# Mixer prologue moved into slots of the in projection, in a hybrid conv, delta-rule and RG-LRU decoder step

### What does this kernel compute?

```python
def hybrid_layer(l, x, c_act, ...):
    mod = (c_act @ p['w_ada'][l] + p['b_ada'][l])[:, None, :]
    sh1, sc1, g1, sh2, sc2, g2 = jnp.split(mod, 6, axis=-1)
    h = rmsnorm(x, p['norm1'][l]) * (1 + sc1) + sh1
    proj = h @ p['w_in'][l]
    a_val, a_gate, qkv, z, b_raw, a_raw, lru_x, lru_g = jnp.split(proj, ...)
    u = a_val * jax.nn.sigmoid(a_gate)
    u, new_conv_a = causal_dwconv(u, s_conv_a, p['conv_a_w'][l])          # 31 taps, 256 channels
    y_a = jax.nn.silu(layernorm(u + p['conv_a_b'][l], ...))
    qkv_c, new_qkv = causal_dwconv(qkv, s_qkv, p['conv_qkv_w'][l])        # 4 taps, 1536 channels
    q, k, v = split(silu(qkv_c)); q = l2norm(q) * 128 ** -0.5; k = l2norm(k)
    beta = jax.nn.sigmoid(b_raw); g = -jnp.exp(a_log) * jax.nn.softplus(a_raw + dt_bias)
    o, new_delta = gated_delta_chunked(q, k, v, g, beta, s_delta)         # triangular inverse per chunk
    y_b = rmsnorm(o, p['gdn_norm'][l]) * jax.nn.silu(z)
    xc, new_conv_lru = causal_dwconv(lru_x, s_conv_lru, p['conv_lru_w'][l])  # 4 taps, 256 channels
    hs, new_lru = rg_lru(xc + p['conv_lru_b'][l], s_lru, ...)
    y_c = rmsnorm(hs * jax.nn.gelu(lru_g), p['lru_norm'][l])
    x = x + g1 * (jnp.concatenate([y_a, y_b, y_c], axis=-1) @ p['w_out'][l])
    h = rmsnorm(x, p['norm2'][l]) * (1 + sc2) + sh2
    f = swiglu(h, ...) if l % 2 == 0 else moe_ffn(h, ...)                 # layer 1: top 2 of 8 experts
    return x + g2 * f, new states
```

### What does the change do?

- The in projection's tiles come in the order lru_x, lru_g, a_val, a_gate, qkv. Its loop is written out, and after each tile p, PE and ACT have a slot p (`beside`, `beside_act`) in which a piece of the prologue stands: b and a (0, 1), LRU gates (2 to 5), cumulative gates (6), sums for y_c (10), sums for the layer norm (15, 16), L2 norms (17 to 19). SiLU of q, k, v goes into ACT's slots 15 to 19.
- Columns b and a: the padded weights (128x32, built by Pool) are the stationary side, in four column groups; ACT copies the rows, PE turns them back.
- L2 norms: ACT squares four heads at once; PE sums them in four column groups, ACT copies, PE turns.
- DVE's order: LRU convolutions, gates, LRU chain, GLU, long convolution (main taps only), y_c between its two tiles, four short convolutions, the layer norm's subtraction, four more, its root, the last four, then the modulation.
- The long convolution's sample taps go to Pool (a product into TMP and a sum per tap), ahead of its copies of the q, k, v states. Slot 15 of PE waits for them (`conv_s`).
- ACT applies tanh and GELU while it copies a tile out.
- All adaLN groups of layer 0 (12) and layer 1 (8) stand in the projection at places listed in ADA_POS, one buffer.
- The four z tiles stand between the chunk preparations, in banks 3 and 4, and the first waits for the modulation that empties bank 4. Their SiLU goes, tile by tile, between ACT's copies in the inversion.
- The fills of moe_in and moe_out become 60 writes of 512 KB, one behind each weight load of the dense FFN.
- y_a and y_c stay in XA and XL; the out projection reads them there. Buffers are renamed accordingly.

```diff
+ADA_POS = ((0, 1, 3, 5, 6, 8, 10, 11, 13, 15, 16, 18), (0, 2, 5, 7, 10, 12, 15, 17))
+TILES = tuple(range(LRU_X, QKV)) + tuple(range(LRU_X)) + tuple(range(QKV, M_IN))
...
+                for p in range(M_CONV):
+                    w_load(io["w_in"][l, TILES[p + RING]], f0, p + RING, f0 + p + 1)
+                    if p in ADA_POS[l][:-1]:
+                        ada_load(AG * g, 0, g)
+                        g += 1
-                if l == 0:
-                    for dram in (xs_d, ys_d):
-                        pads = dram.rearrange("(a p) d -> p a d", p=P)
-                        sp.dma_start(pads, CO[:, 0:D].unsqueeze(1).broadcast_to([P, ROUNDS * TOT // P, D])).then_inc(S["xs_filled"], 16)
...
                             fill3(src, w, g, g - 2 if g > 2 else None)
+                            dram, a = (xs_d, ys_d)[g % 2], g // 2
+                            sp.dma_start(dram[a * P:(a + 1) * P, :], CO[:, 0:D]).then_inc(S["xs_filled"], 16)
...
+        def beside(pe, l, p):
+            if p == 0:
+                for k in range(KD):
+                    for n in range(4):
+                        mm(PB[5][n * Q:(n + 1) * Q, 0:P], WABP[:, k, :], hT[:, k, n * P:(n + 1) * P], ..., tile_position=(0, n * Q))
+                for k in range(KD):
+                    end = mm(PB[5][0:Q, P:P + TS], WABP[:, k, :], hT[:, k, TP:T], ..., tile_position=(0, 0))
...
+            if p in (15, 16):
+                for c in range(2):
+                    if p == 15:
+                        pe.wait_ge(S["yc_sqrt"], 2 * (l + 1))
                         pe.wait_ge(S["conv_a"], 2 * l + c + 1)
+                        pe.wait_ge(S["conv_s"], 2 * l + c + 1)
...
+            def squares_summed(i):
+                for bank, half in ((PB[5], slice(0, HN)), (PB[6], slice(HN, T))):
+                    for hh in range(H):
+                        end = mm(bank[hh * Q:(hh + 1) * Q, 0:HN], ONES[:, 0:Q], LSQ[:, hh, half], ..., tile_position=(0, hh * Q))
...
-            for n in GROUPS[0]:
+            for i, n in enumerate(GROUPS[0]):
                 decays_and_k(n)
+                z_tile(i)
                 kk_and_v(n)
                 kq(n)
+            z_tile(3)
...
+            conv_l(0)
...
+            conv_l(1)
...
+            conv_a(0)
+            dve.wait_ge(S["yc_sqrt"], 2 * (l + 1))
...
+            conv_a(1)
+            for i in range(4):
+                conv_q(i)
+            dve.wait_ge(S["ln_sum"], 2 * l + 1)
...
+                def conv(dst, src, width, w, bias):
+                    for k in range(width):
...
+                            then(pool.tensor_scalar(pv_s(TMP[:, 0, :]), tap(k), w[:, k:k + 1], None, ALU.mult))
+                            a = pool.tensor_tensor(d, d, pv_s(TMP[:, 0, :]), ALU.add)
```

More of the change, by code:

```diff
@@ L200, in build @@
         ROW = [PB[7 - b][:, 0:P] for b in range(2)]
-        MID_ROW = [PB[2 - 2 * b][:, 0:P] for b in range(2)]
+        ZB = PB[3], PB[4]
         PM, PS = [PB[0], PB[2]], [PB[1], PB[3]]
@@ L359, in _ @@
                 ada_load(AG * ADA0[l], 0, ADA0[l] - (1 if l == 0 else 0))
[L360 to L373, removed]
-                if l == 0:
-                    for dram in (xs_d, ys_d):
-                        pads = dram.rearrange("(a p) d -> p a d", p=P)
-                        sp.dma_start(pads, CO[:, 0:D].unsqueeze(1).broadcast_to([P, ROUNDS * TOT // P, D])).then_inc(S["xs_filled"], 16)
+                g = ADA0[l] + 1
+                for p in range(M_CONV):
[3 more added lines that the diff above has]
+                        g += 1
                 stream(lambda j, s: io["w_out"][l, j * 4 + s], FILL["out", l], KD, 4)
@@ L543, in decays_and_k, with mixer_pe @@
+        def mixer_pe(pe, l, z_tile, out_begun):
+            mm = pe.matmul
+            for b in range(2):
+                pe.wait_ge(free_m[b], TILE["z", l] // 2)
+                pe.wait_ge(free_s[b], TILE["z", l] // 2)
+            pe.wait_ge(S["small_exp2"], 6 * (l + 1))
+            pe.wait_ge(S["q_silu"], 12 * l + 2 * H)
             def decays_and_k(n):
@@ new lines, in out_part, with in_projection @@
+                    end = mm(PS[s][:, 0:HN], w, mixed(k)[:, HN:T], start=(k == OTHER[0]), stop=(k == DELTA[-1]))
+                return end
+            def in_projection(l):
+                f0, t0 = FILL["in", l], TILE["in", l]
+                g, pending = ADA0[l], None
+                for p in range(M_CONV):
+                    wait_landed(pe, f0, p, 0)
+                    if t0 + p >= 2:
+                        wait_free(p % 2, (t0 + p) // 2)
+                    tile_mms(slot_of(f0, p), p % 2)
+                    if pending is not None:
+                        ada_turn(pe, pending % 2, pending + 1, slice((pending - ADA0[l]) * AG * G9, (pending - ADA0[l] + 1) * AG * G9))
+                        pending = None
+                    if p in ADA_POS[l]:
+                        wait_ada(pe, g)
+                        ada_mms(pe, 0, ROW[0])
+                        pending = g
+                        g += 1
+                    beside(pe, l, p)
@@ L1011, in rnd, with out_projection @@
+            def out_projection(l):
+                f0, t0 = FILL["out", l], TILE["out", l]
+                for s in range(2):
+                    out_part(l, s, DELTA).then_inc(S["w_used"], 1)
+                for s in range(2, 4):
+                    wait_landed(pe, f0, s, 0)
+                    wait_free(s % 2, (t0 + s) // 2)
+                    tile_mms(slot_of(f0, s), s % 2, mixed)
+                with pe.Fori(1, KD // 4) as j:
                     for s in range(4):
                         wait_landed(pe, f0, s, j)
-                        if not (peeled and t0 + s < 2):
-                            wait_free(s % 2, j * 2 + (t0 + s) // 2)
@@ L1023, in gemm @@
-                if t0 == 0:
-                    rnd(0, True)
-                if stage == "out":
-                    for s in range(2):
-                        out_part(l, s, DELTA).then_inc(S["w_used"], 1)
-                    for s in range(2, 4):
-                        wait_landed(pe, f0, s, 0)
-                        wait_free(s % 2, (t0 + s) // 2)
-                        tile_mms(slot_of(f0, s), s % 2)
-                with pe.Fori(1 if t0 == 0 or stage == "out" else 0, nt // 4) as j:
-                    rnd(j, False)
+                        wait_free(s % 2, j * 2 + (t0 + s) // 2)
@@ new lines, in rows @@
+            def rows(i):
+                act.wait_ge(S["l2_pe"], 4 * l + 2 * i + 1)
+                fn(SQ[:, i, 0:HN], PB[5][:, 0:HN], ACT.Copy)
+                fn(SQ[:, i, HN:T], PB[6][:, 0:HN], ACT.Copy).then_inc(S["l2_sq"], 1)
+            if p == 15:
+                for i in range(3):
+                    silu_of(i)
+                for c in range(2):
+                    act.wait_ge(S["ln_sub"], 2 * l + c + 1)
+                    fn(SQ[:, c, :], XA[:, c, :], ACT.Square).then_inc(S["ln_sq"], 1)
@@ new lines, in beside_act @@
+            if p == 16:
+                act.wait_ge(S["ln_sum"], 2 * l + 2)
+                act.wait_ge(S["yc_ready"], 2 * (l + 1))
+                fn(RS[:, 0:HN], PB[5][:, 0:HN], ACT.Sqrt, scale=1.0 / 256, bias=EPSC[:, 0:1]).then_inc(S["ln_mean"], 1)
+                fn(RS[:, HN:T], PB[6][:, 0:HN], ACT.Sqrt, scale=1.0 / 256, bias=EPSC[:, 0:1]).then_inc(S["ln_mean"], 1)
+                silu_of(3)
+                squares(0)
+                silu_of(4)
+                silu_of(5)
+            if p == 17:
+                rows(0)
+                silu_of(6)
+                silu_of(7)
+                squares(1)
```

569 lines of the change are left out of this document (287 added, 282 removed).

### Where does the old version spend its time?

How to read it: one execution, slowest core, us unless ns; L and a number is a source line. 1 busy time by engine, 2 the same in 40 slices (tenths; PEclk the granted TensorE clock), 3 DMA queues, 4 the chain that set the end, 5 groups by cost and what they waited for, 6 DMA issues and landing times.

```text
span 2206.7 us, 40967 instructions
## 1 busy us (share of the span) xinstructions
PE 1955.1 (89%) x16296; PEld 1706.3 (77%) x16296; DVE 995.3 (45%) x1902; ACT 690.8 (31%) x1426; POOL 130.0 (6%) x202
## 2 busy tenths in 40 slices
PE   4999985789799999997999878996499999999993
PEld 3777774687699999996778666874389989989782
DVE  3297353341433323332696643413362844727534
ACT  2111334330422112212102343303352644626432
POOL 1000001110000000001000011100100000000001
PEclk8999886769899999998999967697699999999995
DMA  8455269202222222222431200010767859769673
GB/s 300 163 177 175 105 248 419 98 3 81 77 83 91 85 68 86 91 72 96 148 132 63 77 2 3 36 48 1 271 203 245 306 181 327 270 229 325 189 253 129
DMA packets 87083, 328.45 MB, mean 149 GB/s; under 512 B 9666, under 2 KB 10274, under 8 KB 85634
## 3 DMA queue, kind: packets, MB, share of 16 engines
q1 hardware_dynamic: 78850, 295.17, 38.6%
q0 software_dynamic: 5120, 20.43, 2.5%
q10 hardware_dynamic: 2944, 10.49, 1.4%
HBM read 276.59 MB, written 49.46 MB: 148 GB/s over the span
## 4 chain that ended last, share of the span: by engine, by line
PE 84%; DVE 6%; ACT 3%; issue 3%; DMA 2%; POOL 1%; SPq 0%; ACTq 0%; DVEq 0%; POOLq 0%
PE PB L987 10%; PE PB L988 10%; PE PB L804 9%; PE PB L806 9%; PE PB L805 9%; PE PB L942 7%; PE PB L939 6%; PE PB L940 3%; PE PB L445 2%; PE PB L533 1%; PE PB L681 1%; PE PB L1055 1%; PE PB L980 1%; PE PB L697 1%; PE PB L981 1%
## 5 line engine op out<-in xcount | busy, mean ns | idle before, releaser
L987 PE MATMUL PB<-hT,ring 128*128 128x288 f32 x960 | 318.0, 413 | 19.3 <-DVE hT L2105 12.2
L988 PE MATMUL PB<-hT,ring 128*128 128x288 f32 x960 | 313.3, 408 | 0.0
L987 PEld LDWEIGHTS PB<-hT,ring 128*128 128x128 f32 x960 | 181.7, 192 | 71.0 <-issue 16.3
L804 PE MATMUL PB<-HH,VH 128*128 128x288 f32 x704 | 209.6, 298 | 17.6 <-DVE HL L1859 15.9
L988 PEld LDWEIGHTS PB<-hT,ring 128*128 128x128 f32 x960 | 184.2, 192 | 51.6
L939 PE MATMUL PB<-XX,UH 128*128 128x512 f32 (+3 forms) x704 | 211.7, 368 | 1.5 <-DVEq L1951 1.5
L805 PE MATMUL PB<-HL,VH 128*128 128x288 f32 x704 | 208.7, 296 | 0.0
L806 PE MATMUL PB<-HH,VL 128*128 128x288 f32 x704 | 208.0, 295 | 0.0
L940 PE MATMUL PB<-XX,UL 128*128 128x256 f32 (+3 forms) x704 | 180.8, 257 | 0.0
L804 PEld LDWEIGHTS PB<-HH,VH 128*128 128x128 f32 x704 | 133.0, 189 | 18.2 <-issue 18.2
L939 PEld LDWEIGHTS PB<-XX,UH 128*128 128x128 f32 x704 | 132.1, 188 | 11.9 <-DVEq L1951 1.7
(11 more groups left out here) (459 smaller groups left out, 3516.7 us busy)
## 6 DMA issues: line engine op xcount, KB each, us to landing
SS<-in_w_ada SPq DMA_DIRECT2D x88, 512.0 KB, 5.6
ring<-in_moe_gu SPq DMA_DIRECT2D x88, 512.0 KB, 4.5
RX<-in_moe_gu SPq DMA_DIRECT2D x88, 512.0 KB, 4.7
ring<-in_w_in SPq DMA_DIRECT2D x48, 512.0 KB, 3.4
ring<-in_ffn_gu SPq DMA_DIRECT2D x46, 512.0 KB, 3.3
RX<-in_moe_dn SPq DMA_DIRECT2D x44, 512.0 KB, 4.3
ring<-in_moe_dn SPq DMA_DIRECT2D x44, 512.0 KB, 4.4
moe_in<-CO SPq DMA_DIRECT2D x1, 15360.0 KB, 50.2
```

What stands on the lines that cost most here:

```text
L804: pe.matmul(out, a[0], b[0], start=first, stop=False)
L987: mm(PM[b][:, 0:HN], w, hT[:, k, 0:HN], start=(k == 0), stop=(k == KD - 1))
L988: end = mm(PS[b][:, 0:HN], w, hT[:, k, HN:T], start=(k == 0), stop=(k == KD - 1))
```

### What were the times without the change?

| | |
|---|---|
| median of 3 runs | 2210.66 us (2210.04 to 2212.44) |
| profiled execution, its own time | 2208.94 us |
| its span, first to last instruction | 2206.7 us |
| mean granted TensorE clock | 0.906 |
| layer 0: in projection, to first inversion step | 56.5 to 236.5, to 360.6 us |
| layer 1: in projection, to first inversion step | 1031 to 1200, to 1312.6 us |

### Did it help?

New time over old: 0.971, so faster.

The changed kernel takes **2148.2 us**, the median of 4 runs (2145.1 to 2149.2), against 2211.55 of the kernel before (2210.0 to 2216.7, 4 runs on the same chip): a ratio of 0.971, 95% interval 0.969 to 0.973. That is 63 us less, and 2148 had been forecast. The profiled execution took 2149.2, its span 2147.2.

The account below looks back on a forecast made before the run. PE, busy 89% of the span, was taken as the bound; layer 0 32.2, layer 1 13.5, fills 17, less 2 for ACT, made 60.7 us off the profiled 2208.94: 2148 (execution 1.7 under the median), range 2108 to 2196.

Parts of the forecast that it names:

- PE's reach of slot 15, Pool's end and the wait: Sums over the long convolution: PE there at 216.3 us, Pool done at 231.5; PE waits 15 us, in layer 1 20.
- one Pool instruction per DVE instruction: Long convolution's sample taps: Pool gets about one instruction in per DVE instruction, so its 122 take 82 us in layer 0.
- rival 1: Pool's sample taps not held back: 0.37 us an instruction, no PE wait at slot 15, 2113 us; chance 0.15.
- DVE's loss: DVE beside Pool's sample taps: loses a fifth of Pool's time, 0.06 us per DVE instruction.
- Rival 2: DVE held for the whole Pool instruction, 0.3 us instead of 0.06: 22.6 us more per layer, 2193; chance 0.12.
- The cheaper forms: PE's b and a columns: 11.7 us down to 3.0 plus 0.4 turn; L2 norms: 14.3 down to 2.0 + 2.7.
- The end of the tiles, the first z tile, the first inversion step: Layer 0's prologue landmarks on PE: forecast at 275.5, 283.8 and 328.4 us.
- Layer 0's stretch: In projection to first inversion step: inversion starts at 328.4 instead of 360.6, 32.2 us less; layer 1 13.5 less.
- The fills: Layer 0's first inversions: issue waits read as instruction fetches queued behind two 15 MB writes; spreading these saves 17 us.
- Rival 4: The issue waits in layer 0's inversion are not the fills' doing and stay: 2165 us; chance 0.08.
- Rival 3: Slower: Pool's taps at slot 15 become the bound; gain gone at 0.92 us an instruction, 2228 at 1.0; chance 0.07.
- ACT's 2 us: Allowance of 2 us lost for ACT's z SiLUs between its copies in the inversion and its fuller slots.

Follow-up runs that it names:

- Experiment 3: Changed kernel with the same sample taps on Pool in 62 instructions per layer instead of 122, each 128 elements instead of 64, the product now a tensor_tensor: 2114.4 us.
- experiment 1: Changed kernel with 120 of Pool's 122 tap instructions per layer left out, only the long convolution's first sample tap kept: 2109.6 us, ratio 0.954.
- experiment 7: Changed kernel with the Pool product for the first decay matrix moved ahead of Pool's output writes and state load: 2148.4 us, ratio 0.971.
- experiment 5: Kernel before with only the two 15 MB fills turned into 60 writes behind the dense FFN's weight loads: 2191.9 us, ratio 0.992.
- experiment 6: Changed kernel with the four z tiles ahead of the three chunk preparations instead of between them, on PE and in ACT's copies: 2181.8 us, ratio 0.986.

### Why was the prediction right, point by point?

- **PE's reach of slot 15, Pool's end and the wait.** Forecast 216.3, 231.5 and 15 us in layer 0, 20 in layer 1; measured 214.2, 229.3, 15.3 and 19.7 (the whole kernel runs 2.1 us ahead by then). The rule "one Pool instruction per DVE instruction", read off two copies in the earlier trace rows, is what the timeline shows beside the main taps, and rival 1 is out: 0.44 and 0.32 us is what Pool takes alone, but 0.82 and 0.57 beside DVE. Experiment 3 halved the number of instructions for the same work, and bore the rule out.
- **DVE's loss.** Taken as 0.06 us per instruction from the earlier trace rows; measured 0 in the long convolution and 0.07 on the main taps of the short ones (825 ns beside Pool, 750 in the same place of experiment 1). Rival 2 (0.3) is out. The page "SBUF — State Buffer" of the Trainium skill, section "Who interferes with whom", has whoever issues first block the other. While DVE runs its taps back to back, the trace shows only Pool held up. Where Pool's operation was long, DVE was held: a sample tap beside the 1.05 us product before the preparation took 1.75 us instead of 0.28. In experiment 7, where the product stands earlier, a main tap that began 0.1 us behind it took 1.48 instead of 0.75, and the sample taps kept 0.28. So DVE's loss of a fifth of Pool's time, read off, came near for the short instructions and not for the long one, to which the prediction did not apply it.
- **The cheaper forms.** b and a: 1.9 + 1.1 and 0.7 for the turn, forecast 3.0 + 0.4. L2 norms: 2.4 + 2.5, forecast 2.0 + 2.7.
- **The end of the tiles, the first z tile, the first inversion step.** Forecast 275.5, 283.8, 328.4 in layer 0; measured 274.3, 283.5, 328.5. That fits better than its terms deserve. The layer had begun 2.1 us early, which no term gave. The clock's dip after the wait is 2.7 us, where I had allowed 1.0; the decay matrix came 4.6 us after PE could have begun it, a wait that I did not see, behind four DMA issues of Pool; and the modulation that I had named as the last condition for z hid that wait, as experiment 7 shows. Layer 0's stretch is 30.0 us shorter by length, 32.2 forecast, and layer 1's 11.6, 13.5 forecast.
- **The fills.** 17 forecast for the group; 18.8 between the two traces, 15.7 and 16.1 in the group by the runs that change only the fills, whose whole effect was 18.5 and 18.6. Rival 4 is out.
- **Rival 3** (0.92 us or more per Pool instruction): the mean, gaps included, is 82.7 us / 122 = 0.68.
- **What the sum left out.** The start, 2.1 less; the rest of layer 0, 3.0 less; layer 1's first group of inversions, 4.4 more; the rest, 1.6 more; ACT's 2 us. Together they moved the sum by under 2. That the number came out within 1 us is luck: the terms missed by 2.2 (layer 0), 1.9 (layer 1) and 1.8 us (fills), not all to the same side.

Where the gain came from, by the runs: the fills 18.5 and the z tiles' place 33.6. No run tests the cheaper forms of b, a and the L2 norms alone. By the rows they save 8.0 + 9.4 us of PE in layer 0 (11.7 and 14.3 against 3.7 and 4.9) and 9.1 + 12.0 in layer 1 (12.8 and 16.8 before), 38.5 in all. These three make 91. The waits at slot 15, which the kernel before did not have in this place, take back 38.6 (experiment 1, with the clock): 52, for 63 measured.

What this leaves out are waits of PE in the kernel before, between the end of its projection and its preparation: 11.4 us in layer 0 and 8.7 in layer 1, none of which the changed kernel has. The longest of each layer:

```profile
PE PB L445 <- DMA SS<-in_w_ada: 5.8, 1, 5.8
...
PE PB L533 <- ACT SQ L1140: 4.2, 1, 4.2
```

The first is a wait for an adaLN load. It is not the fills' doing, for experiment 5, without them, still waits 5.5 us for such loads. With all these waits the parts make 72, more than the 63, and they overlap: the order of experiment 6 has waits of its own (7.9 us for the modulation) that the kernel before had not. So the account is closed for the fills and for the waits at slot 15, and open for how the rest is shared out.

### What carries over to other kernels?

Beside an engine that runs two-input instructions back to back, count Pool's instructions and not its elements: the same work in half as many, each twice as wide, was done in 49 us instead of 83, and took 34 us off the kernel. Price a wait of PE with the slower clock behind it (2 to 3 us here, whether the wait was 3 or 15 us), so that two short waits can cost as much as a longer one; and before removing a wait, ask which condition of the next instruction is met last. Put independent tiles between steps that wait on other engines, and large background writes where instructions are few and long.

### What did the runs show that I had not expected?

- A wait costs PE more than its length: the same matmuls (324 and 325 records) were busy for 43.3, 46.0 and 49.1 us after no, one and two waits.
- Pool's cost for DVE rose with the width: main taps of 753 ns beside 64-element instructions, 795 beside 128-element ones (whose product was also of another kind).
- Sixty writes of 512 KB, one behind each weight load, doubled the FFN's DMA share (0.26 to 0.52) and cost PE nothing, while 30 MB in two writes, at a share of 1.0 beside dense 32x32 matmuls, cost 16 to 19 us.
- Moving the 62 sample taps of a layer off DVE, as 122 instructions, onto an engine that was 94% idle brought nothing.
